# Scores of both heads of a pair issued together, the low-key products on 64 rows each

### What is the reference?

```python
for l in range(DEPTH):                                   # DEPTH = 2
    x = x + 0.5 * swiglu(rmsnorm(x, ffn1_norm[l]), ...)
    h = rmsnorm(x, mix_norm[l])
    proj = h @ w_in[l]
    v_pool, q, k, v = ...                                # q, k, v: (1, 512, 12, 64)
    y_pool = multiscale_pool(v_pool, pool_w[l], pool_scale[l])
    q = apply_partial_rope(q, cos, sin)
    k = apply_partial_rope(k, cos, sin)
    y_attn = dilated_mixture_attention(q, k, v)
    x = x + concatenate([y_pool, y_attn]) @ w_out[l]
    x = x + 0.5 * swiglu(rmsnorm(x, ffn2_norm[l]), ...)

# each branch of dilated_mixture_attention
s = jnp.einsum('bnqrhd,bnkrhd->bnrhqk', qb, kb) * scale
s = jnp.where(valid, s, MASK_VALUE)
p = jnp.exp(s - m)
num = jnp.einsum('bnrhqk,bnkrhd->bnqrhd', p, vb)
# the branches' numerators and denominators are added, then num / den
```

### What was edited?

The scores of the two heads are issued in one go, for the even steps: first the high-key product of each head, each into its own bank, then the low-key product of each. A low-key product now takes only the 64 rows of its head (the other 64 held zeros): rows 0 to 63 for one head and 64 to 127 for the other. One wait on VectorE, for the bank read last, stands before all four, where there was one before each head's. The loop over the steps goes by two, and the order within is new: scores, transposes of g - 2, fill, transposes of g - 1, fill, with the value products, reciprocal rows and pooled products put between.

```diff
                 def scores(g):
                     j, s = g // 8, g % 8
-                    e, a, i = j % 2, s % 2, P * (s // 2)
-                    if s < 2:
-                        pe.wait_ge(qk_lo, l * PAIRS * 4 + (j * 4 + 3 + s))
-                    pe.wait_ge(t_done, l * STEPS + (g + 1))
-                    o = B[(5, 2)[g % 2]]
-                    nc.tensor.matmul(o[:, :], qs[:, e, a, i:i + P], ks[:, e, a, :], start=True, stop=False)
-                    nc.tensor.matmul(o[:, :], qs[:, e, a, i:i + P], kl[:, e, a, :], start=False, stop=True)\
-                        .then_inc(s_done, 1)
+                    e, i = j % 2, P * (s // 2)
+                    if s == 0:
+                        pe.wait_ge(qk_lo, l * PAIRS * 4 + (j * 4 + 4))
+                    pe.wait_ge(t_done, l * STEPS + (g + 2))
+                    for a in range(2):
+                        nc.tensor.matmul(B[(5, 2)[a]][:, :], qs[:, e, a, i:i + P], ks[:, e, a, :], start=True, stop=False)
+                    for a in range(2):
+                        r = slice(HD * a, HD * (a + 1))
+                        nc.tensor.matmul(B[(5, 2)[a]][:, :], qs[r, e, a, i:i + P], kl[r, e, a, :], start=False, stop=True)\
+                            .then_inc(s_done, 1)
...
-                    for s in range(8):
+                    for s in range(0, 8, 2):
                         g = 8 * j + s
-                        if (s == 0 or g == 1) and work:
-                            fill(j, work, FILL[s])
+                        if s == 0 and work:
+                            fill(j, work, FILL[0])
                         scores(g)
-                        if s > 0 and g != 1 and work:
-                            fill(j, work, FILL[s])
-                        if j == PAIRS - 1 and s in OUT_EARLY:
-                            out_blocks(0, OUT_EARLY[s], s == 0)
-                        if s == 1:
-                            value_turn(j)
                         if g == 2:
                             pe.wait_ge(proj_read, l * U_PROJ + 5)
                         if g >= 2:
                             turn(g - 2)
+                        if work:
+                            fill(j, work, FILL[s + 1])
+                        if j == PAIRS - 1 and s == 0:
+                            out_blocks(0, OUT_EARLY[0], True)
+                        if s == 0:
+                            value_turn(j)
                         if s == 2 and j > 0:
                             values(2 * j - 1)
-                        if s == 3 and j > 0:
+                        if g >= 2:
+                            turn(g - 1)
+                        if j == PAIRS - 1 and s == 0:
+                            out_blocks(0, OUT_EARLY[1])
+                        if s > 0 and work:
+                            fill(j, work, FILL[s])
+                        if s == 2 and j > 0:
                             reciprocal_rows(j - 1)
                         if s == 6:
                             values(2 * j)
-                        if j == PAIRS - 1 and s in (1, 4):
+                        if j == PAIRS - 1 and s in (0, 4):
                             pooled_map(s // 4)
```

### What did one profiled run look like?

The page is one execution under the profiler, slowest core; times in us unless marked ns, Lnnn a source line. Parts: engine busy times, 40 slices in busy tenths (PEclk is TensorE's granted clock), DMA queues, the critical chain, the costliest instruction groups (busy, mean ns, idle before and its releaser), DMA issues.

```text
span 2549.3 us, 33140 instructions
## 1 busy us (share of the span) xinstructions
PE 2519.0 (99%) x11989; PEld 2063.5 (81%) x11989; DVE 1329.4 (52%) x1568; ACT 566.9 (22%) x1033; POOL 1519.6 (60%) x858
## 2 busy tenths in 40 slices
PE   9999999999999999999999999999999988999998
PEld 7888888778888888888887778888887776888887
DVE  6555527657555315556137666555227656655512
ACT  2110014652111001110015552110013564111000
POOL 5666666436666666666665536666664322666664
PEclk9999999999999999999999999999999999999999
DMA  5223322113322332322332112332233111332232
GB/s 174 96 93 99 99 91 75 59 43 99 99 94 96 99 98 92 99 99 91 99 97 69 54 54 92 98 122 93 96 100 132 56 37 34 99 99 92 97 99 75
DMA packets 66582, 228.76 MB, mean 90 GB/s; under 512 B 8768, under 2 KB 11456, under 8 KB 66112
## 3 DMA queue, kind: packets, MB, share of 16 engines
q1 hardware_dynamic: 64928, 225.67, 27.0%
q10 hardware_dynamic: 1568, 1.88, 0.2%
HBM read 225.43 MB, written 2.10 MB: 89 GB/s over the span
## 4 chain that ended last, share of the span: by engine, by line
PE 96%; DVE 2%; ACT 1%; issue 1%; DMA 0%; DVEq 0%; SPq 0%; ACTq 0%
PE bank L619 28%; PE bank L621 28%; PE bank L620 28%; PE bank L647 2%; PE bank L806 2%; PE bank L791 2%; PE bank L775 1%; PE bank L653 1%; PE bank L776 1%; PE bank L1037 1%; PE bank L1052 1%; PE bank L1029 0%; PE bank L1028 0%; PE bank L945 0%; PE bank L815 0%
## 5 line engine op out<-in xcount | busy, mean ns | idle before, releaser
L583 POOL TENSOR_TENSOR wl<-raw,wh 128x1024 fp32r<-128x1024 f32 x412 | 1036.8, 2516 | 36.3 <-DVE xl L1658 2.0
L578 POOL TENSOR_SCALAR wh<-raw 128x1024 fp32r<-128x1024 f32 x412 | 445.0, 1080 | 974.7 <-PE bank L621 932.9
L619 PE MATMUL bank<-xh,wh 128*128 128x512 f32 x2088 | 815.1, 390 | 0.0
L620 PE MATMUL bank<-xl,wh 128*128 128x512 f32 x2088 | 813.3, 389 | 0.0
L621 PE MATMUL bank<-xh,wl 128*128 128x512 f32 x2088 | 813.1, 389 | 0.0
L621 PEld LDWEIGHTS bank<-xh,wl 128*128 128x128 f32 x2088 | 392.0, 188 | 82.9
L619 PEld LDWEIGHTS bank<-xh,wh 128*128 128x128 f32 x2088 | 392.0, 188 | 80.8
L620 PEld LDWEIGHTS bank<-xl,wh 128*128 128x128 f32 x2088 | 392.1, 188 | 80.2
L619 PE MATMUL bank<-acth,wh 128*128 128x512 f32 (+1 forms) x902 | 346.4, 384 | 0.0
L620 PE MATMUL bank<-actl,wh 128*128 128x512 f32 (+1 forms) x902 | 346.2, 384 | 0.0
L621 PE MATMUL bank<-acth,wl 128*128 128x512 f32 (+1 forms) x902 | 346.2, 384 | 0.0
(11 more groups left out here) (293 smaller groups left out, 2378.5 us busy)
## 6 DMA issues: line engine op xcount, KB each, us to landing
raw<-in_stream SPq DMA_DIRECT2D x412, 512.0 KB, 3.6
x<-in_x SPq DMA_DIRECT2D x8, 256.0 KB, 5.8
w1k<-in_w1k SPq DMA_DIRECT2D x1, 2048.0 KB, 9.1
w1v_low<-in_w1v SPq DMA_DIRECT2D x1, 1024.0 KB, 6.7
w1v_high<-in_w1v SPq DMA_DIRECT2D x1, 1024.0 KB, 8.9
out_dram<-x SPq DMA_DIRECT2D x4, 256.0 KB, 2.4
out_dram<-x SPq DMA_DIRECT2D x1, 768.0 KB, 3.7
invcount<-in_c_invcount ACTq DMA_DIRECT2D x1, 512.0 KB, 5.4
```

The source lines that it names most:

```text
L578: nc.gpsimd.tensor_scalar(wh[:, h, :, :], src, 1.0, 1.0, ALU.mult, ALU.mult)\
L583: nc.gpsimd.tensor_tensor(wl[:, h, :, :], src, wh[:, h, :, :].bitcast(F32), ALU.subtract).then_inc(split_done, 1)
L619: mm = nc.tensor.matmul(bank, wh[:, slot, k, :], rh, start=start, stop=False)
L620: mm = nc.tensor.matmul(bank, wh[:, slot, k, :], rl, start=False, stop=False)
```

### How long did it take before?

| | |
|---|---|
| time, median of 3 runs | 2549.62 us (2549.46 to 2551.23) |
| the profiled execution | 2551.16 us, span 2549.3 us |
| TensorE (PE) busy | 2519.0 us, 99% |
| VectorE (DVE) busy | 1329.4 us, 52% |
| ScalarE (ACT) busy | 566.9 us, 22% |
| GpSimd (POOL) busy | 1519.6 us, 60% |
| chain that ended last | PE 96%, DVE 2%, ACT 1%, issue 1% |
| L775, high-key products | 96, 46.5 us busy |
| L776, low-key products | 96, 37.8 us busy |

### What did the forecast say?

TensorE was taken as the bound in block 1's two mixers; -10.5 us for slots saved, +8 for waits and +1.6 for the new order gave -0.9 us. It predicted 2549 us, range 2542 to 2560 us.

### Faster or slower?

New time over old: 1.0082, so slower.

The changed kernel takes 2571.77 us (2571.12 to 2573.19, four runs) against 2550.19 us for the kernel before, measured with it: 1.0082 times the time of before, with a 95% interval of 1.0070 to 1.0095. It is slower by 21 us. The profiled execution has a span of 2569.5 us, 20.2 us more than before.

What follows compares the result with a forecast made beforehand.

Steps and rivals of the forecast that it cites:

- TensorE is the bound in the mixers: In block 1's two mixers, TensorE is always busy and waits for nobody, so saved slots and gained waits reach the end.
- Running the two halves at the same time saves a slot of 0.23 us in each of 48 pairs, 10.5 us: Low-key products of a pair overlap on row halves; 48 slots go, about 11 us, taken as 10.5 us saved.
- its strongest way to slower: Row halves don't overlap, or changing to half the array and back costs the slot saved; waits stand alone, about 2559 us.
- The double buffering between the heads goes: Before step 6 and 7 scores, TensorE needs 4.4 us, scores are free after 5.4: about 0.9 us wait in four pairs per mixer.
- All waits together, 8 us: About 0.9 us in four pairs of each mixer, less in the first, something like it in the last: 8 us lost.
- Parting the transposes and value products from each other costs 1.6 us: The new order adds about two returns from a 4-byte product to split ones per pair, at 0.08 us: 1.6 us lost.

### Why was the prediction wrong?

The prediction was 2549 us, no change that counts, in a range of 2542 to 2560; measured were 2571.77 us, 21 us more than before. Two causes make it, of which the first is the greater:

- **Waiting for VectorE, about 13 us.** The change lets both heads' scores begin only when VectorE has read both banks, and a pair's first scores only when it has made the low keys of both heads. Put into the kernel before, with nothing else changed, these waits alone made it 0.52% slower (0.36 to 0.69%), 13 us.
- **The half-array products, 6 to 7 us.** With the low-key products put back on 128 rows, and all else as changed, the loss fell from 0.82% to 0.54%, and each mixer took 3.0 us less.

Point by point:

1. *TensorE is the bound in the mixers, so slots saved or waits gained there reach the end.* Right. Its distances between starts, added up, give the growth of the span.
2. *Running the two halves at the same time saves a slot of 0.23 us in each of 48 pairs, 10.5 us.* This step failed, and even its sign. The halves do overlap: their starts lie 3 ns apart. The Trainium skill ("TensorE: Matmul & The Clock Gate", The mechanism) gives about 4 ns between such tiles, and the trace agrees. But going from 128 rows to 64 and back costs more than the slot. From the last high-key product to the pair took 0.33 us instead of 0.23, from the pair to the next instruction 0.43 us, and the transposes behind it lost 0.06: 0.82 us, where three starts of full products take 0.69. The pair was to save 0.23 us, and it lost 0.13: 6 us lost over 48 pairs, in place of 10.5 saved. The Trainium skill ("TensorEngine Tiling (Array Packing)", Key Properties) says that changing the tiling mode drains TensorE (it empties before it goes on). The trace agrees: the weights for a half were loaded only when their product started, after 0.36 us with no load. A single half product between full ones made the kernel 37 us slower over 96 of them, 0.38 us each; a second pair of halves directly behind the first cost only 0.24 us. So the price is that of the change, not of the half products. The prediction had this as its strongest way to slower, but priced it at no more than the slot saved.
3. *The double buffering between the heads goes, and the scores of step 6 wait for VectorE's reading of step 5.* Right in place and cause. The distance from step 4's scores to step 6's was put at 5.4 us (its terms, 1.1 us until VectorE begins and 4.22 us for its work, give 5.3) and was 5.43. That it comes out so close is in part luck: VectorE began 1.31 us after the scores, not 1.1, and needed 4.06 us from there, not 4.22. The wait itself was put at 0.9 us and was 0.64, since TensorE's own work there was longer than thought, 4.79 us and not 4.4, with nothing saved on the halves.
4. *All waits together, 8 us.* This term failed too: it was too small, at about 14.5 us by the trace. The steps that it counted, step 6 and the last pair, came to 9.2 us. It missed the start of each mixer: the first scores now need the low keys of both heads, and TensorE stood for 1.9 us there in each. VectorE's subtraction for the second head took 2.74 us at that place, beside a GpSimd instruction of 2.67 us, where it takes 0.81 us in the later pairs; the trace of the kernel before has it at 2.78 us already, but there no score waited for it. The prediction also missed that the clock can fall behind such a standstill: TensorE's granted clock stood at 0.57 for 4 us behind it in the second mixer, about 1.4 us.
5. *Parting the transposes and value products from each other costs 1.6 us, 0.08 for each return from a 4-byte product to the split ones.* Wrong, though it weighs little. The first split product behind a transpose does hold its slot for 0.31 us instead of 0.23, but the last transpose before it holds its own for 0.03 instead of 0.11: together 0.343 us against 0.336. With 7 more returns in a mixer that is 0.1 us over both. The kernel with the new order on full rows isn't told apart from the one with the waits alone, 2565.9 and 2565.1 us, so no cost of the order is shown.

With the waits at 14.5 us by the trace (13 by the kernel that has them alone) and the halves at 6 to 7, the sum is 19 to 21.5 us; measured were 21, and 20.2 in the profiled execution.

### To carry to other kernels

Packing two small products into the array pays when many of them follow each other; for one pair between full products, set the slot saved against the way in and out, here 0.23 us against 0.36 (0.10 on the way in, 0.20 on the way out, 0.06 on the transposes behind). Before a wait is merged into the later of two, walk through the other engine's work between the two events, over every step, also where the loop starts and ends: there no fill work covers it. An engine that is 52% busy can still be the one that is waited for when its longest piece of work lies between the two reads that now count together.

### What was not expected of the hardware?

- Half-array weights aren't loaded under a full product, nor full ones under a half product, while both load under a product of their own kind: 0.36 and 0.24 us without a load around a pair of halves, 0.11 us from start to load inside a run of halves.
- On columns the kernel before shows both. Its fp32r products on 64 of the columns (L916, 16 in a row on the same columns) begin 0.23 us after a full one, and a full one begins 0.23 us after them, as if nothing had changed. But the value products, which alternate between two halves of the columns, show the sign that the row halves show:

```profile
464.06 0.60 PE L791 MATMUL bank<-ident,sc 128*128 128x128 f32 x4
464.59 1.49 PEld L806 LDWEIGHTS bank<-sq,vtok 128*64 128x64 f32 x16 [0.17 <-issue]
464.60 1.95 PE L806 MATMUL bank<-sq,vtok 128*64 128x256 f32 x16
466.47 0.19 PEld L775 LDWEIGHTS bank<-ks,qs 128*128 128x128 f32 x1 [0.39 <-issue]
466.47 0.50 PE L775 MATMUL bank<-ks,qs 128*128 128x512 f32 x1
```

  (Timeline of the kernel before.) Their first load begins only with its product, 0.20 us behind the last transpose, where transposes are 0.11 apart; the next full product begins 0.31 us behind their last pair, where the pairs are 0.21 apart, and its load waits until then. So a price of going to a part of the array and back could be seen before the change. No run here tests it by itself.
- The same VectorE instruction on 64x512 elements took 0.68 us or, in the kernel with the keys' rotation put later, 2.11 us, the latter beside a GpSimd instruction of 2.65 us on two operands. The Trainium skill ("SBUF — State Buffer", Summary: rules for kernel authors) says that when a VectorE instruction has two inputs in SBUF and a GpSimd one reads SBUF, the one issued second waits until the first has finished. The trace agrees so far that VectorE's ended 0.55 us after GpSimd's, at 547.83 and 547.28. At the start of the first mixer of the changed kernel it is the same: GpSimd's ended at 403.06 and VectorE's at 403.61, and that is the wait that cost most at one place.
- After the standstill of 1.9 us at the start of a mixer the granted clock fell in one of the two mixers or in both: in the changed kernel in the second alone (0.57), with the products back on 128 rows in the first alone (0.52 from 405 to 408 us, 1.00 in the second), with the waits alone in the first (0.54), with the later rotation in both (0.65 and 0.62), and with the low pair issued twice in both (0.57 and 0.57). That is 7 of 10 standstills; in the two kernels without one, the kernel before and the one with the halves alone, it didn't fall there.
